# Encoder trunk on one core: norm factors by a power on GpSimd, narrow pooling bands, pool scale folded into the weights, gate pieces by token tile

## Time and profile before

| what | value |
|---|---|
| time, median of 3 runs | 1426.88 us (1424.85 to 1426.97) |
| the profiled execution's own time | 1427.06 us |
| its span | 1425.3 us |
| TensorE matmuls busy | 1363.0 us, 96% |
| VectorE busy | 1161.8 us, 82% |
| ScalarE busy | 1005.7 us, 71% |
| GpSimd busy | 64.1 us, 4% |
| chain that ended last, TensorE's share | 88% |
| TensorE busy from 366 to 373 us | 2.05 of 7.00 us |
| TensorE busy from 390 to 400 us | 5.67 of 10.00 us |
| TensorE busy from 408 to 416 us | 4.86 of 8.00 us |

### The profile page before, as it was taken

How to read it: one execution, slowest core, us unless ns; L and a number is a source line. 1 busy time by engine, 2 the same in 40 slices (tenths; PEclk the granted TensorE clock), 3 DMA queues, 4 the chain that set the end, 5 groups by cost and what they waited for, 6 DMA issues and landing times.

```text
span 1425.3 us, 19188 instructions
## 1 busy us (share of the span) xinstructions
PE 1363.0 (96%) x6780; PEld 1146.2 (80%) x6780; DVE 1161.8 (82%) x1244; ACT 1005.7 (71%) x1166; POOL 64.1 (4%) x63
## 2 busy tenths in 40 slices
PE   5999999999879999999999999999999999989997
PEld 5866999998668888887887888888788888868876
DVE  4776655556679989998998998999899899979984
ACT  4545644445557878788788787878888787768874
POOL 1230000000040000000000000000000000000000
PEclk9999999999989999999999999999999999999999
DMA  8401954357359999989989998998999999999920
GB/s 319 178 0 32 392 209 151 119 207 266 133 180 368 353 335 395 394 323 395 395 325 392 396 396 321 397 394 321 395 393 360 357 395 394 396 336 383 363 102 30
DMA packets 175585, 427.24 MB, mean 300 GB/s; under 512 B 3760, under 2 KB 8496, under 8 KB 175408
## 3 DMA queue, kind: packets, MB, share of 16 engines
q1 hardware_dynamic: 171072, 412.10, 77.5%
q0 software_dynamic: 3024, 11.01, 2.0%
q10 hardware_dynamic: 1440, 3.48, 0.7%
HBM read 420.28 MB, written 6.29 MB: 299 GB/s over the span
## 4 chain that ended last, share of the span: by engine, by line
PE 88%; DVE 6%; ACT 3%; issue 1%; DMA 1%; ACTq 0%; SPq 0%; DVEq 0%
PE G L1209 17%; PE G L1211 17%; PE G L1210 17%; PE Y L1209 10%; PE Y L1211 10%; PE Y L1210 10%; PE G L1505 2%; DVE lo_ring L702 1%; DVE ring L764 1%; ACT hi_ring L421 1%; DMA ring<-in_w_in 1%; PE G L1303 1%; PE Y L1323 1%; DVE xT_lo L732 1%; PE G L1427 0%
## 5 line engine op out<-in xcount | busy, mean ns | idle before, releaser
L702 DVE TENSOR_TENSOR lo_ring<-ring,hi_ring 128x1024 fp32r<-128x1024 f32 x692 | 837.4, 1224 | 173.5 <-ACT hi_ring L421 131.3
L421 ACT ACTIVATE hi_ring<-ring 128x1024 fp32r<-128x1024 f32 x692 | 731.2, 1061 | 274.8 <-PE G L1211 163.4
L1209 PE MATMUL G<-hi_ring,xT_hi 128*128 128x512 f32 x896 | 356.1, 397 | 10.9 <-DVE lo_ring L702 5.8
L1211 PE MATMUL G<-lo_ring,xT_hi 128*128 128x512 f32 x896 | 350.9, 392 | 0.0
L1210 PE MATMUL G<-hi_ring,xT_lo 128*128 128x512 f32 x896 | 350.3, 391 | 0.0
L1209 PE MATMUL Y<-hi_ring,mT_hi 128*128 128x512 f32 x568 | 223.9, 394 | 0.0
L1211 PE MATMUL Y<-lo_ring,mT_hi 128*128 128x512 f32 x568 | 221.3, 390 | 0.0
L1210 PE MATMUL Y<-hi_ring,mT_lo 128*128 128x512 f32 x568 | 221.1, 389 | 0.0
L1209 PEld LDWEIGHTS G<-hi_ring,xT_hi 128*128 128x128 f32 x896 | 169.1, 189 | 47.7 <-DVE lo_ring L702 8.8
L1211 PEld LDWEIGHTS G<-lo_ring,xT_hi 128*128 128x128 f32 x896 | 169.1, 189 | 36.3
L1210 PEld LDWEIGHTS G<-hi_ring,xT_lo 128*128 128x128 f32 x896 | 169.4, 189 | 33.8
(11 more groups left out here) (227 smaller groups left out, 988.4 us busy)
## 6 DMA issues: line engine op xcount, KB each, us to landing
ring<-in_moe_wg SPq DMA_DIRECT2D x56, 2048.0 KB, 10.6
ring<-in_moe_wu SPq DMA_DIRECT2D x56, 2048.0 KB, 11.7
ring<-in_moe_wd SPq DMA_DIRECT2D x56, 2048.0 KB, 11.7
ring<-in_ffn_wg SPq DMA_DIRECT2D x5, 2048.0 KB, 7.9
ring<-in_ffn_wu SPq DMA_DIRECT2D x5, 2048.0 KB, 10.1
ring<-in_ffn_wd SPq DMA_DIRECT2D x5, 2048.0 KB, 8.3
ring<-in_ple_gate_w SPq DMA_DIRECT2D x4, 2048.0 KB, 7.9
ring<-in_w_in SPq DMA_DIRECT2D x3, 2048.0 KB, 17.4
```

The costliest lines, as they stand in the source:

```text
L421: act.activation(hi_ring[:, n % AHEAD, :], where, ACT.Copy).then_inc(hi_done, 1)
L702: dve.tensor_tensor(lo_ring[:, n % AHEAD, :], where, hi_ring[:, n % AHEAD, :].bitcast(F32), ALU.subtract).then_inc(lo_done, 1)
L1209: pe.matmul(dst, s_hi, m_hi, start=start, stop=False, skip_group_check=True)
L1211: return pe.matmul(dst, s_hi, m_lo, start=False, stop=stop, skip_group_check=True)
```

```diff
-    misc = sb("misc", [P, 2048])
+    misc = sb("misc", [P, 2112])
-    bands = misc[:, 0:2048].rearrange("p (t g n) -> p t g n", t=T, g=4)
-    scale_row = misc[:, 0:D]
+    bands = misc[:, 0:T * 4 * BAND].rearrange("p (t g n) -> p t g n", t=T, g=4)
+    scale_row = misc[:, T * 4 * BAND:T * 4 * BAND + D]
...
# ScalarE
+        def square(i, t):
+            act.wait_ge(h_ready, T * i + t + 1) if i else act.wait_ge(x_in[t], 16)
+            act.activation(tok[:, t, :], h[:, t, :], ACT.Square, scale=D ** -0.5, accum_out=ss[:, i, t:t + 1]).then_inc(ss_done, 1)
+
         def norm(i):
-            act.activation(std[:, i, 0:1], eps[:, 0:1], ACT.Sqrt).then_inc(warm, 1)
-            act.wait_ge(warm, i + 1)
             for t in range(T):
-                act.wait_ge(h_ready, T * i + t + 1) if i else act.wait_ge(x_in[t], 16)
-                act.activation(tok[:, t, :], h[:, t, :], ACT.Square, accum_out=ss[:, i, t:t + 1]).then_inc(ss_done, 1)
-                act.wait_ge(ss_done, T * i + t + 1)
-                act.activation(std[:, i, t:t + 1], ss[:, i, t:t + 1], ACT.Sqrt, bias=eps[:, 0:1], scale=1.0 / D).then_inc(std_done, 1)
+                square(i, t)
...
         act.dma_start(bands, a["bands"].rearrange("p (t g n) -> p t g n", t=T, g=4)).then_inc(band_in, 16)
+        act.dma_start(scale_row, a["pool_scale"][0:1, :].broadcast_to([P, D])).then_inc(scale_in, 16)
         hi_upto(FIRST[g0 + 1] - 1 + AHEAD)
         norm(2)
-        hi_upto(FIRST[g0 + 3] - 3 + AHEAD)
-        gate(FIRST[g0 + 3])
-
-        norm(3)
-        hi_upto(FIRST[g0 + 3] - 1 + AHEAD)
+        hi_upto(PB - 3)
+        act.activation(unused[:, 0:1], eps[:, 0:1], ACT.Sigmoid)
+        act.wait_ge(rstd_done, T * 3)
+        for b in range(2 * T):
+            if b < 2 * T - 1:
+                act.wait_ge(bank_done, 3 * 2 + b + 1)
+            else:
+                act.wait_ge(pe_piece, PB - 2)
+            act.activation(tok[:, b // 2, (b % 2) * 512:(b % 2 + 1) * 512], Y[:, b, :], ACT.Sigmoid,
+                           scale=rstd[:, 2, b // 2:b // 2 + 1]).then_inc(sig_gate, 1)
+            if b >= 2:
+                square(3, b - 2)
+
+        act.wait_ge(pool_scaled, 2)
+        hi_upto(PB - 1)
         act.activation(rw_hi[:, :, :], rw, ACT.Copy).then_inc(rw_hi_done, 1)
         norm_hi(3)
-        act.wait_ge(tr_done, 4 * KT)
-        act.dma_start(scale_row, a["pool_scale"][0:1, :].broadcast_to([P, D])).then_inc(scale_in, 16)
-        hi_upto(PB - 2 + AHEAD)
+        hi_upto(PB + 1)
...
# VectorE
-        for t in range(T):
-            factor(2, t)
-        lo_upto(FIRST[g0 + 3] - 3 + AHEAD)
-        gate(0)
+        lo_upto(PB - 6)
+        dve.wait_ge(slot_in[slot_of(ND - 1)], 16 * fills_of(ND - 1))
+        dve.wait_ge(scale_in, 16)
+        for s in range(2):
+            w = ring[:, slot_of(ND - 1), s * PIECE:(s + 1) * PIECE].rearrange("p (g k n) -> p g k n", g=2, k=2)
+            for g in range(2):
+                row = scale_row[:, (2 * s + g) * 256:(2 * s + g + 1) * 256].unsqueeze(1).broadcast_to([P, 2, 256])
+                ins = dve.tensor_tensor(w[:, g], w[:, g], row, ALU.mult)
+            ins.then_inc(pool_scaled, 1)
+            lo_upto(PB - 5 + s)
+        lo_upto(PB - 3)
+
+        def scale_tok(t):
+            dve.wait_ge(rstd_done, T * 3 + t + 1)
+            dve.tensor_scalar(tok[:, t, :], h[:, t, :], rstd[:, 3, t:t + 1], None, ALU.mult).then_inc(tok_done, 1)
+
+        for b in range(2 * T):
+            gate(0, b)
+            if b == 2:
+                scale_tok(0)
         dve.wait_ge(h_ready, T * 4)
-        norm(3)
-        lo_upto(FIRST[g0 + 3] - 1 + AHEAD)
+        scale_tok(1)
+        lo_upto(PB - 1)
...
             for t in range(T):
-                dve.tensor_tensor(tok[:, t, c], Y[:, 2 * t + s, :], scale_row[:, c], ALU.mult).then_inc(scaled, 1)
-            for t in range(T):
-                dve.wait_ge(scaled, T * s + t + 1)
-                dve.tensor_tensor(h[:, t, c], h[:, t, c], tok[:, t, c], ALU.add).then_inc(h_ready if s else pooled, 1)
+                dve.tensor_tensor(h[:, t, c], h[:, t, c], Y[:, 2 * t + s, :], ALU.add).then_inc(h_ready if s else pooled, 1)
+        lo_upto(PB)
         norm_lo(4)
-        for t in range(T):
-            factor(4, t)
+        lo_upto(PB + 1)
...
# between the mask and the ranks, before
-        dve.wait_ge(gap_exp, 1)
-        link(dve.tensor_scalar(one_more, ex, 1.0, None, ALU.add))
-        link(dve.reciprocal(p1, one_more))
-        link(dve.tensor_tensor(p2, p1, ex, ALU.mult))
-        for t in range(T):
-            ins = dve.tensor_scalar(gate_a[:, t, :], hot1[:, t, :], p1[:, t:t + 1], None, ALU.mult)
-        link(ins)
-        for t in range(T):
-            ins = dve.scalar_tensor_tensor(out=gate_a[:, t, :], in0=hot2[:, t, :], scalar=p2[:, t:t + 1], in1=gate_a[:, t, :],
-                                           op0=ALU.mult, op1=ALU.add)
-        link(ins)
-        dve.tensor_copy(last_gate, gate_a[:, :, MAIN])
...
# behind the slot table, after
         dve.sem_inc(tabs_done, 1)
+        dve.wait_ge(gap_exp, 1)
+        link(dve.tensor_scalar(one_more, ex, 1.0, None, ALU.add))
+        link(dve.reciprocal(p1, one_more))
+        link(dve.tensor_tensor(p2, p1, ex, ALU.mult))
+        dve.tensor_tensor(last_gate, hot1[:, :, MAIN], p1, ALU.mult)
+        link(dve.tensor_tensor(one_more, hot2[:, :, MAIN], p2, ALU.mult))
+        link(dve.tensor_tensor(last_gate, last_gate, one_more, ALU.add))
...
# GpSimd
+        pool.memset(minus_half[:, :], -0.5)
+
+        def factors(i):
+            for t in range(T):
+                pool.wait_ge(ss_done, T * i + t + 1)
+                pool.tensor_scalar(ss[:, i, t:t + 1], ss[:, i, t:t + 1], EPS, None, ALU.add).then_inc(ss_eps, 1)
+                pool.wait_ge(ss_eps, T * i + t + 1)
+                pool.tensor_tensor(rstd[:, i, t:t + 1], ss[:, i, t:t + 1], minus_half[:, 0:1], ALU.pow).then_inc(rstd_done, 1)
...
# TensorE
+        def gate_tile(n, u, t, c):
+            k = KT - 4 + u
+            return three(Y[:, 2 * t + c, :], xT_hi[:, k, t * P:(t + 1) * P], xT_lo[:, k, t * P:(t + 1) * P],
+                         hi_ring[:, (n + u) % AHEAD, c * 512:(c + 1) * 512], lo_ring[:, (n + u) % AHEAD, c * 512:(c + 1) * 512],
+                         False, u == 3)
...
-            for k in range(KT - 2):
+            for k in range(KT - 4):
                 rows(first + 2 + k, xT_hi[:, k, :], xT_lo[:, k, :], Y, k == 0, False)
-            last_rows(first + KT, [(xT_hi[:, k, :], xT_lo[:, k, :]) for k in (KT - 2, KT - 1)], Y)
+            n = first + KT - 2
+            for u in range(4):
+                pe.wait_ge(lo_done, n + u + 1)
+                for c in range(2):
+                    ins = gate_tile(n, u, 0, c)
+                    if u == 3:
+                        ins.then_inc(bank_done, 1)
+            for c in range(2):
+                for u in range(4):
+                    ins = gate_tile(n, u, 1, c)
+                    if c:
+                        piece(n + u, ins)
+                if c == 0:
+                    ins.then_inc(bank_done, 1)
...
             for k in range(KT):
-                ins = pe.matmul(G8[:, k, :], tok[:, t, k * P:(k + 1) * P], bands[:, t, k // 2, :],
+                if t == 0 and k == 6:
+                    pe.wait_ge(h_ready, T * 4)
+                ins = pe.matmul(G8[:, k, t * (SEQ - BAND):t * (SEQ - BAND) + BAND], tok[:, t, k * P:(k + 1) * P], bands[:, t, k // 2, :],
                                 start=(t == 0 and k % 2 == 0), stop=(t == T - 1), skip_group_check=True)
```

More of the change, by code:

```diff
@@ L24 @@
 P = 128
+BAND = 136
 D = 1024
@@ L166, in kernel_program @@
     ss = sb("ss", [P, 6, T])
-    std = sb("std", [P, 6, T])
     rstd = sb("rstd", [P, 6, T])
@@ L170, in kernel_program @@
     unused = sb("unused", [P, 2])
+    minus_half = sb("minus_half", [P, 1])
     s_small = sb("s_small", [P, 64])
@@ L274, in kernel_program @@
     h_ready = sem("h_ready")
-    warm = sem("warm")
-    ss_done, std_done, rstd_done, tok_done = sem("ss_done"), sem("std_done"), sem("rstd_done"), sem("tok_done")
+    ss_eps = sem("ss_eps")
+    ss_done, rstd_done, tok_done = sem("ss_done"), sem("rstd_done"), sem("tok_done")
     tr_done, nhi_done, nlo_done = sem("tr_done"), sem("nhi_done"), sem("nlo_done")
@@ L288, in kernel_program @@
     ptok_tr, p_hi, p_lo, sig_gate, gated = sem("ptok_tr"), sem("p_hi"), sem("p_lo"), sem("sig_gate"), sem("gated")
-    scaled, pooled = sem("scaled"), sem("pooled")
+    pool_scaled, pooled = sem("pool_scaled"), sem("pooled")
     bank_done = sem("bank_done")
@@ L534, in _ @@
         last_group = max(c[2] for c in DENSE if c[0] == "ffn_wg")
-        act.wait_ge(std_done, T * 2)
+        act.wait_ge(ss_done, T * 2)
         for i in range(2):
@@ L554, in _ @@
                 act.activation(mT_hi[:, b:b + f, :], ffn_act[:, 0:f, :], ACT.Copy).then_inc(fhi, 1)
[L556 to L566, removed]
         g0 = [n for n in range(ND) if DENSE[n][0] == "proj0"][0]
```

(32 more changed lines are left out.)

## The result

The changed kernel took 1420.05 us (median of 5 runs, 1418.66 to 1421.19). The kernel before took 1426.88 us on the same chip. The ratio is 0.9958, 95% interval 0.9941 to 0.9975, so the change made the kernel 3.6 to 8.4 us faster. The profiled execution took 1418.66 us, its span is 1416.6 us.

A forecast was written before the change was run, and what follows sets the result against it. TensorE is busy 96% of the span, so gains come only where it waits: pooling and before the last gate. 7.0 us plus 1.9 us, less 0.6 us for GpSimd, gives 8.3 us faster: 1418.6 us, range 1415.0 to 1421.8.

The forecast's parts named there:

- Stretch as a whole: Pooling stretch, about 366 to 416 us: 7.0 us gained from bands, scale and router, before 0.6 us against for GpSimd.
- The terms for the scale: Pooling stretch: scale multiplications and the scale row wait leave the path; only about 1.2 us counts, behind the weight matmuls.
- the router: After pooling: moving the gate pieces behind the slot table gives about 0.5 us.
- Splitting on ScalarE and VectorE holds the gain to 5.3 us: Up to the first transposed pair: near 373 instead of 378.7 us, with two pieces still to split holding the gain.
- Table load and roots before the last gate: Norm before the last gate, after 1388 us: removing table load and roots gives 1.16 + 0.2 + 2 x 0.29 = 1.9 us.
- GpSimd, 0.6 us against: Two GpSimd factors on the path: each estimated 0.3 us more than root and reciprocal, 0.6 us lost.
- the strongest way to a slower kernel: Power on GpSimd takes over 6 us per call; five exposed calls put the time near 1435 us; slower had chance 0.03.

## Why the prediction was right, and where it was not

The prediction said 8.3 us faster, 1418.6 us. Measured were 1426.88 us before and 1420.05 us after, 6.8 us faster, inside the stated range of 1415.0 to 1421.8.

**Main cause.** The gain lies between the last gate matmul and the first expert, where the traces differ by 6.79 us. 4.72 us of it is there when the first pool-weight matmul starts (13.77 us behind the last gate matmul before, 9.05 after), and comes from token tile 0 being finished early: its sigmoids, gating, square, inverse root and scaling run beside the last gate matmuls, and its band matmuls run in the wait for tile 1. With the token order and GpSimd's power kept, but the bands at full width again, the first weight matmul was at 9.09 us, so these two parts give all of the 4.7 us. Neither does it alone: with only two gate pieces taken by tile it came at 10.72 us, with the roots back on ScalarE (and tile 0 scaled behind the gating of tile 1, as the roots then demand) at 10.57 us, and the power alone on the kernel before gave nothing (13.79 us). The shares depend on what is already in: the narrow bands alone on the kernel before gave 2.39 us, and the token order without the power 0.81 us beyond them. The order without the power and with wide bands was not run. These distances are from one trace of each kernel. In whole time the kernel with the wide bands and the late scale showed no gain (ratio 0.9998, 0.9988 to 1.0008), as the late load of the scale row took all but 0.42 us of the 4.68 us again.

About 1.4 us more comes from the scale that was folded into the weights (multiplied into the output again, the experts began 1.42 us later), 0.6 us from the shorter router chain (4.93 to 4.33 us from the logits copy to the first selection matrix), and 0.8 us behind that chain. About 0.75 us was lost again at norm 4, to GpSimd.

**Stretch as a whole, 6.4 us forecast: right in size, in part by luck.** Forecast were 7.0 us less 0.6 us for GpSimd, and 6.8 us came. The terms for the scale (1.2, measured 1.3 to 1.4) and the router (0.5, measured 0.6) held. But 0.6 us less than forecast came at the first weight matmul, GpSimd cost more than was set down for it, and 0.8 us came at a place for which nothing was forecast; these misses nearly cancel.

**"Splitting on ScalarE and VectorE holds the gain to 5.3 us": wrong reason, 4.7 us came.** The first weight matmul waited for TensorE's own band matmuls. I had taken about half of their time for the narrow ones; tile 1's took 3.3 us where tile 0's took 2.1: TensorE had been idle for 2.12 us, and behind that it ran them at a granted clock of 0.56, that is, mostly at its 1.2 GHz level. The Trainium skill, TensorE: Matmul & The Clock Gate, Part 1, has only two levels of that clock, half and full, and by that a mean of 0.56 is a stretch nearly all at the lower one; no window read for this document lies under 0.50 or over 1.00, which agrees. The narrow bands were counted as part of the gain. Alone on the kernel before they gave 2.4 us there, but beside the new token order they gave 0.04 us: with wide bands TensorE was idle for 0.53 us between the tiles and kept 1.00, with narrow ones for 2.12 us and did not. The splitting stood close behind: VectorE could write the first low part of the pooled tokens only from 373.05 us on, 7.98 us behind the gate. By that and its 0.4 us for one such part, faster bands would have gained another 0.7 us at most. That is an estimate, and it comes out near the 5.3 us of the forecast.

**Table load and roots before the last gate, 1.9 us forecast: wrong, 0.1 us came.** This is the step that failed. The chain of waits ran through ScalarE there, and the terms were added up from its rows as if nothing stood behind them. But TensorE's matmuls of the last projection piece ended just as early: its transposes start 4.54 us after the first scatter matmul with the roots, without them, and with GpSimd's power alone. The chain named the last of two nearly equal waits; ScalarE's next step began 1.03 us after those transposes before, and 0.85 us after them now. Without this term the forecast would have been 6.4 us, 1420.5 us.

**GpSimd, 0.6 us against: too little.** The power itself took 0.56 us, far from the 6 us a call that I had named as the strongest way to a slower kernel. (The time of that way was also added up wrongly: five exposed calls of over 6 us are over 30 us, which gives about 1448 us or more and not 1435.) From the end of the last square to the instruction that uses the factor the way was 0.57 us before at norm 4 and is 1.68 us now, and at norm 3 1.04 us instead of 0.62, in all about 1.5 us. Part of it is a collision, GpSimd and VectorE after the change:

```profile
369.02 0.22 POOL L1131 TENSOR_SCALAR ss<-ss 128x1 f32<-128x1 f32 x1 [3.38 <-ACT tok L445]
...
385.82 1.22 DVE L700 TENSOR_TENSOR lo_ring<-ring,hi_ring 128x1024 fp32r<-128x1024 f32 x1
386.19 0.92 POOL L1131 TENSOR_SCALAR ss<-ss 128x1 f32<-128x1 f32 x1 [0.17 <-ACT tok L445]
387.20 0.56 POOL L1133 TENSOR_TENSOR rstd<-ss,minus_half 128x1 f32<-128x1 f32 x1
```

The same one-column addition took 0.22 us where VectorE was idle, and 0.92 us where VectorE was splitting a piece; it ended 0.07 us after that split. The Trainium skill, SBUF — State Buffer, section SBUF: two separate sides, describes one shared port pair that VectorE and GpSimd hold for a whole instruction, an operation of VectorE with two SBUF inputs among the holders; the 0.92 us agree with it. With the roots back on ScalarE, in the kernel otherwise changed, the stretch from the first weight matmul to the logits copy was 12.92 us instead of 13.67, 0.75 us shorter.

**Not foreseen, 0.8 us more.** Between the first selection matrix and the expert transposes 28.59 us became 27.80 us. VectorE there waits twice on small operations that end with GpSimd's large ones; before, then after:

```profile
409.61 1.78 DVE L1012 TENSOR_SCALAR rt<-rt 128x16 f32<-128x16 f32 x1
411.42 2.31 DVE L1013 SCALAR_TENSOR_TENSOR rt<-rt,cst 128x2 f32<-128x2 f32 x1
...
401.18 7.80 POOL L1149 TENSOR_SCALAR tok<-h,rstd 128x1024 f32<-128x1024 f32 x2 [306.06 <-DVEq L999]
408.95 4.76 POOL L1152 TENSOR_TENSOR tok<-tok,misc 128x1024 f32<-128x1024 f32 x2
```

```profile
401.56 0.94 DVE L1008 TENSOR_SCALAR rt<-rt 128x16 f32<-128x16 f32 x1
402.54 2.31 DVE L1009 SCALAR_TENSOR_TENSOR rt<-rt,cst 128x2 f32<-128x2 f32 x1
...
393.84 6.25 POOL L1155 TENSOR_SCALAR tok<-h,rstd 128x1024 f32<-128x1024 f32 x2 [6.09 <-DMA misc<-in_ffn_gain]
400.06 4.77 POOL L1158 TENSOR_TENSOR tok<-tok,misc 128x1024 f32<-128x1024 f32 x2
```

GpSimd's two scalings took 7.80 us before and 6.25 us after, so its multiplications, and with them VectorE's waits, ended earlier, although GpSimd began 0.7 us later behind the selection matrix (1.02 us before, 1.72 after). The scalings took 7.56 to 7.80 us in the three traces with the old router chain and 6.25 to 6.72 us in the five with the new one, in which VectorE runs the six small operations there before it splits. No run changes that chain alone, so this is not shown to be the cause.

**The spans differ by more than the change gives.** 2.04 of the 8.7 us between the two profiles lie ahead of the last gate matmul. 1.66 us of that is one group of eight convolution matmuls, 3.59 us before and 1.93 us after, at another granted clock. Windows over the convolution, before and after:

```profile
82.00:110.00 28.00, 26.40 (x116) 18.48 (x114) 19.13 (x55) 15.75 (x45) 7.00 (x11) 0.94 0.00 1
```

```profile
82.00:110.00 28.00, 26.40 (x122) 18.11 (x120) 21.05 (x60) 16.20 (x47) 6.94 (x11) 1.00 0.00 1
```

The change does not explain this. Of eight traces four have 0.94 there and the last gate matmul at 367.1 to 367.9 us (the kernel before and three variants of the changed one), and four have 1.00 and 364.6 to 365.1 us (the changed kernel, one variant of it and two of the kernel before). The token order, the power, the narrow bands, the early scale and the new router chain are each in on both sides and out on both sides. Times of one and the same kernel also lie in groups: the changed kernel with only two gate pieces taken by tile took 1419.1 and 1419.2 us in two executions and 1421.7 to 1422.6 us in four.

## What to carry to other kernels

Before a saving is taken from the chain of waits, look at what the other engines do at that moment: the saving is capped by the next wait behind it, and where two waits end within 0.2 us of each other, as before the last gate here, shortening one alone gives 0.1 of 1.9 us. Parts of a change that fill or shorten the same wait do not add up: narrow bands gave 2.4 us alone and nothing beside the new order. Before a distance between two traces is credited to a change, compare the granted clock along it: 1.6 us of a 3.1 us gain here was a stretch of expert matmuls that ran at 1.00 in one trace and at 0.71 in the other. And when work is moved later, check the loads that its end releases: moving the splits put a 2 MB load beside a small one that then took 7.1 us instead of 3.7.

## What the runs showed of the hardware beyond expectation

- Less work did not end sooner: 16 band matmuls of 256 columns at a granted clock of 1.00 took 3.4 us, and 16 of 136 columns, after 2.12 us of idle TensorE, took 3.3 us at 0.56.
- The lower clock did not follow every wait of such a length: the expert matmuls ran at 1.00 behind 2.71 us (wide bands, late scale) and 3.46 us (power alone) of idle TensorE, and at 0.71 behind 3.26 us (before) and 2.43 us (after). The difference was 1.6 us.
- A GpSimd power of 128x1 elements took 0.56 us, and its one-column addition 0.22 us, or 0.92 us while VectorE split a piece, and 2.37 us (at 150.13 us in the changed kernel) beside two splits that took 2.35 us together (from 150.06 us).
- The convolution stretch, 82 to 110 us, ran at a granted clock of 0.94 or 1.00 in different traces, whichever parts of the change were in. The traces with the lower clock reached the last gate matmul 2.0 to 3.3 us later, a third to a half of the change under study.
